# HGRN projection of a one-core layer stack: three high parts, one low part and the Silu of the output gate are issued at other places

### What does this kernel compute?

```python
def hgrn2_mixer(h, w_in, lb, norm_w, w_out):      # h: 1 x 256 x 1024, 8 heads of 128
    proj = h @ w_in                               # 1024 x 4096: q, f, i, g
    q = jax.nn.silu(proj[..., :fd])
    f = proj[..., fd:2 * fd]
    i = proj[..., 2 * fd:2 * fd + D_MODEL]
    g = proj[..., 2 * fd + D_MODEL:]
    f_t = lb + (1.0 - lb) * jax.nn.sigmoid(f)     # lb is 0 in this layer
    log_f = jnp.log(jnp.maximum(f_t, F_FLOOR))
    k = (1.0 - lb) * jax.nn.sigmoid(-f)
    o = hgrn2_chunkwise(q, k, log_f, i)           # sum over s <= t of (q_t k_s exp(cum_t - cum_s)) i_s
    o = head_rmsnorm(o, norm_w) * jax.nn.silu(g)
    return o @ w_out
```

### What was edited?

The high part of block 28 is issued ahead of the first exponent and not behind it; the high part of block 31 is issued ahead of the second exponent and not behind it. The low part of block 27 is issued ahead of the second `keep` and the first differences. The Silu over the whole output gate (128 x 2048) leaves the end of this program block, with its wait for the last `keep`, and becomes ScalarE's first instruction in the next one, ahead of its first copy of scores. An unused semaphore is dropped.

```diff
                     act.activation(soft[:], soft[:], ACT.Ln, bias=1.0).then_inc(act_step, 1)
-                    weights.high(act, 28)
+                    weights.high(act, 29)
                     act.wait_ge(diff_ready, 1)
                     act.activation(diff[:], diff[:], ACT.Exp).then_inc(exped, 1)
-                    weights.high(act, 31)
+                    weights.high(act, 32)
                     act.wait_ge(diff_ready, 2)
                     act.activation(diff[:], diff[:], ACT.Exp).then_inc(exped, 1)
-                    weights.high(act, 32)
-                    act.wait_ge(n_read, 4)
-                    act.activation(out_gate[:], out_gate[:], ACT.Silu)
...
                         if h == 3:
                             weights.low(dve, 26)
-                    weights.low(dve, 27)
+                    weights.low(dve, 28)
                     step(last)
                     keep(1)
                     decays(dve, 0).then_inc(diff_ready, 1)
...
+                        act.activation(out_gate[:], out_gate[:], ACT.Silu)
                         keep(0)
                         for n in range(2, 8):
                             act.wait_ge(diff_ready, n + 1)
```

More of the change, by code:

```diff
@@ L2906, in hgrn2 @@
             x_parts = token_parts(own)
-            with own, signals("t_ready", "t_read", "n_ready", "n_read", "g_copied", "act_step", "dve_step", "diff_ready", "exped",
+            with own, signals("t_ready", "t_read", "n_ready", "n_read", "act_step", "dve_step", "diff_ready", "exped",
                               "scaled", "scored", "kept", "placed", "pool_step", "zeroed", "masks_ready", *PARTS, *PreNorm.SIGNALS) as (
-                    t_ready, t_read, n_ready, n_read, g_copied, act_step, dve_step, diff_ready, exped,
+                    t_ready, t_read, n_ready, n_read, act_step, dve_step, diff_ready, exped,
                     scaled, scored, kept, placed, pool_step, zeroed, masks_ready, *sems):
```

### What did one profiled run look like?

One profiled execution on the slowest core, in us unless ns is written; L12 is line 12 of the kernel. 1 busy time (PEld: TensorE's weight loads), 2 busy tenths in 40 slices (PEclk: granted clock), 3 DMA queues, 4 the chain that ended last, 5 costly groups with the idle time before them and its releaser, 6 DMA issues. The chain is left out here.

```text
span 3247.3 us, 48320 instructions
## 1 busy us (share of the span) xinstructions
PE 2957.0 (91%) x19343; PEld 2605.5 (80%) x19343; DVE 2135.7 (66%) x3333; ACT 1577.1 (49%) x2500; POOL 91.4 (3%) x132
## 2 busy tenths in 40 slices
PE   7898998899999998878989699989998679999997
PEld 6897876679999997756978599768987679999997
DVE  5456498766666666365655666665555758888887
ACT  3443313344444444254443544554345358787875
POOL 0000000000000000200000000000000200000000
PEclk9998999999999999888999899989999779999999
DMA  6443488865665554203444244423553049898895
GB/s 265 157 163 150 166 333 341 329 216 206 219 220 207 204 197 175 107 27 130 181 161 164 78 162 176 156 83 138 179 184 130 1 174 335 335 339 321 329 342 198
DMA packets 76684, 647.57 MB, mean 199 GB/s; under 512 B 6088, under 2 KB 31176, under 8 KB 34016
## 3 DMA queue, kind: packets, MB, share of 16 engines
q1 hardware_dynamic: 49440, 620.05, 51.1%
q10 hardware_dynamic: 27072, 25.17, 2.4%
HBM read 631.56 MB, written 13.63 MB: 199 GB/s over the span
## 5 line engine op out<-in xcount | busy, mean ns | idle before, releaser
L346 DVE TENSOR_TENSOR weight_lo<-ring,weight_hi 128x1024 fp32r<-128x1024 f32 x236 | 288.6, 1234 | 266.9 <-ACT weight_hi L339 259.2
L1172 PE MATMUL ps<-x_hi,up_hi 128*128 128x256 f32 x1632 | 460.9, 282 | 3.4 <-DVE up_lo L1261 3.2
L1175 PE MATMUL ps<-x_lo,up_hi 128*128 128x256 f32 x1632 | 459.8, 282 | 0.0
L1176 PE MATMUL ps<-x_hi,up_lo 128*128 128x256 f32 x1632 | 459.8, 282 | 0.0
L1266 DVE TENSOR_TENSOR down_lo<-ring,down_hi 128x1024 fp32r<-128x1024 f32 x182 | 222.9, 1225 | 166.4 <-ACT down_hi L1225 166.4
L339 ACT ACTIVATE weight_hi<-ring 128x1024 fp32r<-128x1024 f32 x236 | 245.2, 1053 | 178.8 <-PE ps L516 113.0
L1172 PEld LDWEIGHTS ps<-x_hi,up_hi 128*128 128x128 f32 x1632 | 311.2, 191 | 11.5 <-DVE up_lo L1261 4.0
L1175 PEld LDWEIGHTS ps<-x_lo,up_hi 128*128 128x128 f32 x1632 | 311.3, 191 | 6.8
L1176 PEld LDWEIGHTS ps<-x_hi,up_lo 128*128 128x128 f32 x1632 | 311.2, 191 | 0.0
L1225 ACT ACTIVATE down_hi<-ring 128x1024 fp32r<-128x1024 f32 x182 | 193.2, 1062 | 231.8 <-PE ps L1197 231.8
L494 PE MATMUL ps<-x_hi,weight_hi 128*128 128x256 f32 x1024 | 293.4, 287 | 8.4 <-DVE weight_lo L346 7.8
(11 more groups left out here) (540 smaller groups left out, 6341.8 us busy)
## 6 DMA issues: line engine op xcount, KB each, us to landing
ring<-in_stream SPq DMA_DIRECT2D x181, 2048.0 KB, 7.8
ring<-in_experts SPq DMA_DIRECT2D x121, 1536.0 KB, 8.5
ring<-in_stream SPq DMA_DIRECT2D x22, 1536.0 KB, 6.4
gates<-kept_gates ACTq DMA_DIRECT2D x12, 1024.0 KB, 8.8
kept_gates<-away_first ACTq DMA_DIRECT2D x8, 768.0 KB, 10.7
kept_gates<-away_last ACTq DMA_DIRECT2D x8, 768.0 KB, 9.2
params_mix<-in_mix SPq DMA_DIRECT2D x1, 3072.0 KB, 22.3
params_ln<-in_ln SPq DMA_DIRECT2D x2, 1024.0 KB, 5.4
```

The lines of the kernel that those rows point to most:

```text
L346: dve.tensor_tensor(self.place(self.lo, b), self.raw(b), self.place(self.hi, b), ALU.subtract).then_inc(self.split, 1)
L1172: last = pe.matmul(out, hi[:, o:o + P], x_hi[:, k, :], start=(k == 0), stop=False)
L1175: pe.matmul(out, hi[:, o:o + P], x_lo[:, k, :], start=False, stop=False)
L1176: last = pe.matmul(out, lo[:, o:o + P], x_hi[:, k, :], start=False, stop=(k == DK - 1))
```

### How long did it take before?

| | |
|---|---|
| timed runs, median (lowest to highest) | 3244.98 us (3242.43 to 3245.84) |
| profiled execution, its own time | 3249.05 us |
| its span | 3247.3 us |
| TensorE busy | 2957.0 us (91%) |
| VectorE busy | 2135.7 us (66%) |
| ScalarE busy | 1577.1 us (49%) |
| 2425.0 to 2473.0 us, an earlier part of the HGRN projection | TensorE 48.00 us busy, granted clock 1.00 |
| 2485.5 to 2516.0 us, its end | TensorE 22.31, VectorE 20.65, ScalarE 9.63 us busy of 30.50, granted clock 0.94 |
| 2504 to 2508, 2508 to 2512, 2512 to 2516 us | granted clock 1.00, 0.86, 0.71 |
| starts of successive 512-column products of block 31 | 2510.03, 2510.26, 2510.49 us; later 2512.27, 2512.70, 2513.12 us |

### What was expected?

The prediction took a chain between the engines, not TensorE alone, as the bound. Terms: 3.9 + 1.6 + 1.9 = 7.4 us, less 0.4 given back, leaves 7.0: 3238.0 us, 8 times in 10 between 3234.0 and 3241.5.

### Did it help?

New time over old: 0.9971, so close to no change.

The diff moves two high parts of weights (of blocks 28 and 31; the title's "three" is one too many), the low part of block 27 and the Silu. The changed kernel takes 3234.51 us (median of 6 executions, 3228.13 to 3242.62), the kernel before 3244.65 us (median of 6, 3242.43 to 3246.15; the 3244.98 us ahead of the prediction are the median of three of them). The ratio is 0.9971 with a 95% interval of 0.9959 to 0.9983: 9.4 us less, 5.5 to 13.3 by the interval. A second set of ten executions of the same kernel, beside 19 of the kernel before, gave 0.9975 (0.9965 to 0.9985), 8.1 us less.

A forecast was written before the change was run, and what follows sets the result against it.

The forecast's parts named there:

- TensorE's last block starts 3.9 us sooner: Last weights block (31): its low part moves from 2508.41 to about 2504.5 us, so TensorE starts it 3.9 us sooner.
- Those 1.1 us: VectorE's first differences start 1.1 us later; taken off the 1.8 plus 2.9 us that block 31's low part gains.
- A wait of about 1.3 us ahead of block 31 instead of 3.59: TensorE's shorter wait keeps the clock at 1.00; block 31 takes about 2.9 instead of 4.5 us, 1.6 us less.
- The Silu of 1.91 us out of the block's end: End of the program block: the Silu leaves the chain behind the last gate copy, saving 1.9 us.
- The next block gives 0.4 us back: Next block's start: Silu and table load, about 3.2 us, fit into ScalarE's 3.98 us standing; only 0.4 us is lost.
- The strongest way to be slower: Next block: scores start at full clock before the Silu is done, the clock falls further behind; 10 us lost, 3248 us.

### Why was the prediction right?

Each block of weights passes three engines: ScalarE copies its high part, VectorE subtracts that to get the low part, and TensorE multiplies both. The main cause of the gain is the place of one instruction in ScalarE's program: the copy of the high part of the last of the 32 blocks (block 31), taken out from behind an exponent for which ScalarE had to wait. All stretches here run in the trace from VectorE's first combining step into `cum` to the next program block's first scaling of q. Moved alone, that copy shortened the stretch from 40.51 to 36.03 us and the kernel by 0.14% (ratio 0.9986, 0.9977 to 0.9996). Put back alone in the changed kernel, it lengthened the stretch from 33.16 to 38.65 us, and of the kernel's gain nothing clear of noise was left (0.9997, 0.9984 to 1.0010). The Silu's 1.92 us are the second cause. The high part of block 28 is the third, with an estimated 1.2 us by differences between kernels; it was not tested by itself.

The prediction was 3238.0 us, 7.0 us less, between 3234.0 and 3241.5. Measured were 3234.51 us, 0.5 us inside the fast end of that range, and 9.4 us less by the ratio (5.5 to 13.3); a second set had 8.1 us less (4.9 to 11.4). So the mechanism carries the result, but that the first median still fell into the range was in part luck. Term by term:

- TensorE's last block starts 3.9 us sooner: 3.95 us (from 32.52 to 28.57 us behind the start of the stretch). The size is right, its working is not quite. The prediction took 1.8 and 2.9 us for VectorE's two waits for high parts, less 1.1 us by which VectorE's first differences, on which ScalarE's first exponent waits, start later. That is 3.6 us, but the start of the low part that it then wrote is 3.9 us sooner. In the trace, the first wait of 1.79 us went, but VectorE now waits 0.84 us for the first exponent, so 0.95 us were left where 0.7 were reckoned; the second wait gave 3.00 us. The slip and the term set too small made up for each other.
- Those 1.1 us were the cost put on the move of the low part of block 27. Put back alone, that part shortened the stretch by 0.23 us (33.16 to 32.93), so this part of the change gives nothing.
- A wait of about 1.3 us ahead of block 31 instead of 3.59, so that the clock holds, worth 1.6 us: the wait was 1.07 us, its products stood 0.23 us apart, and from its start to the copy of its group it took 3.05 instead of 4.53 us, 1.48 us less. Right. The runs bear out the clock's part in both directions: behind waits of 0.56, 1.03 and 1.07 us ahead of this block the clock stayed at 2.4 GHz, and behind waits of 3.58, 3.59 and 4.08 us it came down to 1.2 GHz, in each trace that had them.
- The Silu of 1.91 us out of the block's end: from the last copy to the next block 1.54 instead of 3.46 us, 1.92 us less. Right. The sum is 7.35 us where 7.4 was forecast.
- The next block gives 0.4 us back: this is the step that was mis-sized, and its sign was wrong. The cost itself is there. With the Silu moved, VectorE's second scaling of q comes 7.40 us behind the block's first, the length of ScalarE's own row of table load, Silu, copies, table load and exponent; with the same parts moved and the Silu at its old place it came after 6.97 us, 0.43 us sooner. But in the kernel before it came after 8.03 us, because its first scores (TensorE's products of the scaled q and k) were made at a low clock (0.51 granted over their first 2 us). TensorE stood 3.50 us ahead of these scores there and stands 1.58 us now, and they begin at the upper level (1.00). That happened also in the two kernels with the Silu moved whose block 31 had run at the lower clock, so it goes with the shorter pause and not with the clock of the block ahead of it. The prediction left this out. So 0.63 us are gained there, and the net is 7.35 + 0.63 = 8.0 us, not 7.0.
- The strongest way to be slower was a clock that falls in another pattern over the 90 us behind, at a price of 10 us. It happened in part: in the first trace of the changed kernel 32 products took 6.49 instead of 3.84 us and the next block 68.09 us, 2.0 more than before. In the second trace of the same kernel it was 65.44 us. So the change does not force this loss of 2.65 us; whether it makes it likelier is not shown.

The 8.0 us lie within both intervals. The remaining 1.4 us up to the first median need no cause, with intervals of 4 us to either side.

The table load: the Trainium skill, page "ScalarE: Activation LUTs", section "What ACT_TABLE_LOAD costs", gives about 1283 ns for the load and 1380 ns more for a drain with each switch. The trace agrees on the first (1.28 us) and shows nothing of the second: the Silu began at 2509.02 us, 1.29 us after its load, and the copies before the next load ended at 2511.90, 0.02 us ahead of it. The measurement decides, and with it the load and the Silu, 3.20 us together, fit into the 3.98 us that ScalarE had stood ahead of its first copy of scores.

The clock: block 31's products of 512 columns stood 0.43 us apart at the lower level and 0.23 us at the upper. The Trainium skill, page "TensorE: Matmul & The Clock Gate", section "Wait — 56ns, not 53.3ns?", gives 426.7 and 215.7 ns for this width; the first agrees with the trace, the second is 6% short of it, and the trace is taken.

### What carries over to other kernels?

On an engine that runs in program order, look for a short instruction that feeds the busiest engine and stands behind one that must wait for a long chain; take it out first, and reckon its worth as the whole shift of the consumer's last piece, not as the idle time beside it. Add what the shorter wait does to TensorE's clock in the block behind it, and look at TensorE's pause ahead of the next program block in the same way. When a change is worth less than the spread of one execution, find a start mark that it can't touch, measure from there in the trace, and leave the whole kernel's time to the medians.

### What did the runs show of the hardware?

- The spread of one execution: in eight traces, VectorE's first combining step, with the same instructions up to it in every kernel, lay between 2468.30 and 2477.17 us, 8.9 us apart. Behind that mark, with the clock unchanged, rows repeated to a hundredth or two (a stretch of 33.16 us twice; the last block of weights starting 28.57 us behind it in three traces). The kernel before ranged from 3234.96 to 3254.55 us in 31 executions.
- After a wait of 3.58 to 3.59 us TensorE's clock fell 1.0 us into the next work in one trace and before its first product in another: 4.53 against 5.53 us for the same block. TensorE and VectorE had the same instructions ahead, ScalarE had one table load more in the first. After 3.28 to 3.30 us in the next program block, the same 32 products took 3.84, 5.46 to 5.47, or 6.49 us, the first and the last in two executions of one program.
- TensorE's pause ahead of the next program block's scores went with the clock they began at: 1.58 us left it at 1.00 over their first 2 us in all five traces, also where the work ahead had run at the lower level; 3.50 us gave 0.51 to 0.82 in the three others.
